# Expert routing table of the first round built by TensorE instead of through DRAM, and a new order of products and weight loads

**Profiler page.** One profiled execution on the slowest core, in us unless ns is written; L12 is line 12 of the kernel. 1 busy time (PEld: TensorE's weight loads), 2 busy tenths in 40 slices (PEclk: granted clock), 3 DMA queues, 4 the chain that ended last, 5 costly groups with the idle time before them and its releaser, 6 DMA issues.

```text
span 1419.8 us, 15632 instructions
## 1 busy us (share of the span) xinstructions
PE 1136.0 (80%) x6430; PEld 581.2 (41%) x6430; DVE 370.4 (26%) x842; ACT 282.5 (20%) x584; POOL 159.9 (11%) x197
## 2 busy tenths in 40 slices
PE   5999999997989981977777748988896378777881
PEld 3444445664988441322222214464344222222220
DVE  2511220345666212111111122039512111111114
ACT  4111211217011230111111113026423011111113
POOL 0000000353600003111111000000000311111100
PEclk9999999999999995899998979999898598888995
DMA  9111100000005116699999965032003189999985
GB/s 374 63 60 59 61 0 0 0 1 1 4 4 198 80 53 253 234 415 407 400 406 387 393 270 218 0 140 117 1 30 144 50 332 401 400 399 412 402 330 195
DMA packets 27734, 273.13 MB, mean 192 GB/s; under 512 B 7632, under 2 KB 8656, under 8 KB 17744
## 3 DMA queue, kind: packets, MB, share of 16 engines
q1 hardware_dynamic: 17936, 255.33, 43.9%
q0 software_dynamic: 9728, 16.81, 3.3%
HBM read 265.68 MB, written 23.21 MB: 203 GB/s over the span
## 4 chain that ended last, share of the span: by engine, by line
PE 62%; DMA 21%; DVE 8%; ACT 4%; issue 2%; POOL 2%; SPq 1%; DVEq 0%; POOLq 0%; ACTq 0%
DMA arena<-w_gu_dram 18%; PE bank L566 14%; PE bank L854 11%; PE bank L805 8%; PE bank L978 5%; PE bank L862 5%; PE bank L649 4%; PE bank L607 2%; PE bank L614 2%; DVE arena L1688 2%; PE bank L888 1%; PE bank L550 1%; PE bank L509 1%; PE bank L796 1%; PE bank L982 1%
## 5 line engine op out<-in xcount | busy, mean ns | idle before, releaser
L854 PE MATMUL bank<-arena 128*64 128x512 f32 x1024 | 262.2, 671 | 106.5 <-DMA arena<-w_gu_dram 102.8
L854 PEld LDWEIGHTS bank<-arena 128*64 128x64 f32 x1024 | 84.8, 154 | 281.4 <-issue 233.4
L566 PE MATMUL bank<-arena 128*128 128x512 f32 x448 | 194.7, 593 | 0.8 <-ACT arena L1070 0.8
L566 PEld LDWEIGHTS bank<-arena 128*128 128x128 f32 x448 | 84.6, 190 | 108.0 <-issue 106.9
L862 PE MATMUL bank<-arena 128*64 128x512 f32 x512 | 116.9, 598 | 2.2 <-ACT arena L1204 2.2
L805 PE MATMUL bank<-arena 128*128 128x512 f32 x256 | 112.7, 594 | 0.7 <-ACT arena L1282 0.7
L1612 DVE TENSOR_TENSOR arena<-arena,bank 128x256 f32<-128x256 f32 x32 | 13.5, 421 | 358.1 <-ACT arena L1200 358.1
L1200 ACT ACTIVATE arena<-bank 128x256 f32<-128x256 f32 x32 | 12.3, 384 | 345.4 <-PE bank L854 345.4
L805 PEld LDWEIGHTS bank<-arena 128*128 128x128 f32 x256 | 47.5, 190 | 56.3 <-issue 54.7
L978 PE MATMUL bank<-arena 128*128 128x512 f32 x160 | 68.9, 593 | 0.7 <-ACT arena L1070 0.7
L1783 POOL DMA_INDIRECT tab_dram<-arena,rowi x16 | 15.5, 970 | 447.0 <-DVE rowi L1596 442.7
(11 more groups left out here) (245 smaller groups left out, 1258.9 us busy)
## 6 DMA issues: line engine op xcount, KB each, us to landing
arena<-w_gu_dram SPq DMA_DIRECT2D x32, 4096.0 KB, 19.1
arena<-w_dn_dram SPq DMA_DIRECT2D x32, 2048.0 KB, 8.3
arena<-w_in_dram SPq DMA_DIRECT2D x7, 2048.0 KB, 7.8
arena<-w_out_dram SPq DMA_DIRECT2D x2, 4096.0 KB, 20.2
arena<-yk_dram SPq DMA_DIRECT2D x16, 512.0 KB, 7.2
arena<-w_qkv_dram SPq DMA_DIRECT2D x3, 2048.0 KB, 13.5
h_dram<-arena SPq DMA_DIRECT2D x8, 512.0 KB, 2.6
arena<-mconst_dram SPq DMA_DIRECT2D x1, 3072.0 KB, 19.4
```

Of the source, the lines that this page charges most:

```text
L566: i = mm(pb[m % 4][:, :], wchunk[c % 3][:, k, (m % 4) * P:(m % 4 + 1) * P], HT[:, k, :], start=(k == 0), stop=(k == KT - 1))
L854: i = mm(out[cols, :], xT[:, k, cols], w[:, h, k, :], start=(k == 0), stop=(k == KT - 1))
```

**Old kernel.**

| | us |
|---|---|
| median of 3 runs | 1431.56 (1431.16 to 1433.17) |
| the profiled execution | 1421.57 |
| its span, first to last instruction | 1419.8 |
| PE busy | 1136.0 (80%) |
| DVE, ACT, POOL busy | 370.4, 282.5, 159.9 |
| mean granted TensorE clock | 0.903 of full speed |
| experts of layer 0, first gate/up to last down | 570.15 to 832.6 |
| experts of layer 1, the same | 1129.2 to 1388.8 |

**Task.**

```
g_logit = (t @ w_group);   g_sel = top_k(g_logit, 1);   p_sel = softmax(g_logit)[g_sel]
e_sel   = (t @ w_expert).reshape(T, 4, 8)[g_sel];   top_v, top_i = top_k(e_sel, 2)
comb    = p_sel * one_hot(g_sel) * sum(softmax(top_v) * one_hot(top_i))
hg      = silu(t @ w_gate[g]) * (t @ w_up[g]);   out += (hg * comb) @ w_down[g]      # for each group g
```

**Change tried.**

- **Table of the first round.** DVE makes three more tensors: `tok_of` (the token's number plus one where its one-hot is set), `rank_of` (one-hot by rank, whose sum is the rank) and `slot_of` (a one-hot of the rank over 64 slots). PE multiplies `slot_of` by `tok_of` in 16 calls, each with 64 columns of weights and 16 of moving data, summed over the eight (choice, token tile) parts. The result in PSUM is the first round's table, transposed already: 128 slots by 16 pairs. DVE turns it into the lists for these 16 columns. Six instructions on 16 columns take the place of five on 128.
- **The table in DRAM stays**, for the later rounds. Its eight indirect stores now come on POOL behind the first four gathers, and its load is issued by POOL too. PE transposes it after pair 3, and DVE makes the other columns' lists then (`later_slots`). The largest count moves to another bank and behind the lists.
- **First gathers** take their indices from `gat_i` and not from a copy of one column.
- **Order of products.** In `four` the order on PE becomes: gate/up of e, transposes of x of e+1, transposes of the product of e, down of e. ACT and DVE follow.
- **Gate/up weights** load as two DMAs of 2 MB, each with the rows k 0 to 3 or 4 to 7 of both experts: two pieces of 8 KB for each partition. Each half has a semaphore, and PE waits for the second half only after the products of the first.

```diff
+            def load_gate_up(j, src):
+                src = src.rearrange("p (h k n) -> p h k n", h=2, k=KT)
+                for c in range(2):
+                    ks = slice(4 * c, 4 * c + 4)
+                    sp.dma_start(gu[j][:, :, ks, :], src[:, :, ks, :]).then_inc(w_gs[j][c], 16)
...
-                sp.wait_ge(r_sc, 128 * (L + 1))
-                sp.dma_start(tab_sb, tab_dram[L][:, :]).then_inc(r_val, 16)
...
-                        sp.dma_start(gu[j], g_src).then_inc(w_gs[j], 16)
+                        load_gate_up(j, g_src)
...
# PE
+                i.then_inc(r_rk, 1)
                 for u in range(NT):
-                    i = mm(pb[3][:, NT * NEXP:(NT + 1) * NEXP], ones, oh[:, 2, u, :], start=(u == 0), stop=(u == NT - 1))
+                    i = mm(pb[5][:, 0:NEXP], ones, oh[:, 2, u, :], start=(u == 0), stop=(u == NT - 1))
                 i.then_inc(r_rk, 1)
-                pe.wait_ge(r_val, 16 * (L + 1))
-                tr(pb[4][:, 0:P], tab_sb, ident).then_inc(r_tt, 1)
-                pe.wait_ge(r_fl, L + 1)
+                pe.wait_ge(r_oh, 2 * L + 2)
+                for n in range(2 * NT):
+                    for h in range(2):
+                        i = mm(pb[4][CAP * h:CAP * h + CAP, 0:NPAIR], slot_of[:, n, :], tok_of[:, n, h:NEXP:2],
+                               start=(n == 0), stop=(n == 2 * NT - 1))
+                i.then_inc(r_tt, 1)
+                pe.wait_ge(r_fl, 2 * L + 1)
...
-                    pe.wait_ge(w_gs[j % 2], (e - j % 2) * 8 + (16 + 8 * B))
...
-                    gate_up_products(pb[2 + j % 2], xgT[j % 2], gu[j % 2]).then_inc(e_GU, 1)
+                    for c in range(2):
+                        pe.wait_ge(w_gs[j % 2][c], (e - j % 2) * 8 + (16 + 8 * B))
+                        i = gate_up_products(pb[2 + j % 2], xgT[j % 2], gu[j % 2], range(4 * c, 4 * c + 4))
+                    i.then_inc(e_GU, 1)
...
                         gate_up(e, j)
-                        if not (first and j == 0):
-                            act_transposes(e - 1, (j - 1) % 4)
                         if not (last and j == 3):
                             transposes(e + 1, (j + 1) % 4)
-                        if not (first and j == 0):
-                            down(e - 1, (j - 1) % 4)
+                        act_transposes(e, j)
+                        down(e, j)
...
-                four(0, first=True)
+                four(0)
+                pe.wait_ge(r_val, 16 * (L + 1))
+                tr(pb[7][:, 0:P], tab_sb, ident).then_inc(r_tt, 1)
...
# DVE
+                pair_of = oh[:, 0:2, :, :]
+                v.tensor_tensor(tok_of, pair_of.rearrange("p k t e -> p (k t) e"), bc(token1, [P, 2 * NT, NEXP], 2), ALU.mult)
-                dve.wait_ge(r_rk, L + 1)
+                dve.wait_ge(r_rk, 2 * L + 1)
...
+                link(v.tensor_tensor(rank_of, pair_of, bc(rps, [P, 2, NT, NEXP], 1), ALU.mult))
+                link(v.tensor_reduce(rowf[:, :, :], rank_of, AXX, ALU.add))
+                rows = rowf.rearrange("p k t -> p (k t)")
+                v.tensor_tensor(slot_of, bc(rows, [P, 2 * NT, CAP], 2), bc(slot_row, [P, 2 * NT, CAP], 1),
+                                ALU.is_equal).then_inc(r_oh, 1)
...
+                dve.wait_ge(r_tt, 2 * L + 1)
+                link(v.tensor_scalar(tab_val[:, first], pb[4][:, first], 0.0, NOROW + 1.0, ALU.is_equal, ALU.mult))
+                link(v.scalar_tensor_tensor(tab_val[:, first], pb[4][:, first], -1.0, tab_val[:, first], ALU.add, ALU.add))
+                ids(first).then_inc(r_fl, 1)
...
# POOL
                 for j in range(4):
-                    g_.tensor_copy(gcur[:, j:j + 1], gat_i[:, j:j + 1]).then_inc(e_cg, 1)
-                    pool.wait_ge(e_cg, B + j + 1)
-                    gather(j, j, gcur[:, j:j + 1])
+                    gather(j, j, gat_i[:, j:j + 1])
+                pool.wait_ge(tab_init, 32)
+                pool.wait_ge(r_row, L + 1)
+                for k in range(2):
+                    for t in range(NT):
+                        g_.indirect_dma_start(table, bass.IndirectOffsetOnAxis(rowi[:, k, t:t + 1], 0),
+                                              tokid[:, k * NT + t:k * NT + t + 1], None).then_inc(r_sc, 16)
+                pool.wait_ge(r_sc, 128 * (L + 1))
+                g_.dma_start(tab_sb, tab_dram[L][:, :]).then_inc(r_val, 16)
```

More of the change, by code:

```diff
@@ L50, in persistent_constants @@
     c[:, 492:492 + ROUNDS - 1] = CAP * np.arange(1, ROUNDS)[None, :]
+    c[:, 936:1000] = np.arange(CAP)[None, :]
+    for n in range(2 * NT):
+        c[:, 1000 + n] = n * P + r + 1
     c[:, 512:640] = r[:, None] // CHUNK == r[None, :] // CHUNK
@@ L285, in trunk_program @@
         rt_ge = rt[:, 1312:1312 + 8 * (ROUNDS - 1)].rearrange("p (n r) -> p n r", n=8)
+        slot_of = units(88).rearrange("p (n s) -> p n s", n=2 * NT)
+        tok_of = units(89)[:, 0:256].rearrange("p (n e) -> p n e", n=2 * NT)
+        rank_of = units(89)[:, 256:512].rearrange("p (k t e) -> p k t e", k=2, t=NT)
         coef = sb("coef", [P, 8, NT])
@@ L359, in trunk_program @@
         r_sc, r_hd = sem("ids_scattered"), sem("h_stored")
-        w_gs, w_ds = sems("gate_up_loaded", 2), sems("down_loaded", 2)
+        w_gs, w_ds = [sems(f"gate_up_loaded{j}_", 2) for j in range(2)], sems("down_loaded", 2)
         e_xg = sems("expert_gathered", 4)
@@ L848, in _, with gate_up_products @@
             out_proj(0, mixer_output)
-            def gate_up_products(out, xT, w):
-                for k in range(KT):
+            def gate_up_products(out, xT, w, ks=range(KT)):
+                for k in ks:
                     for h in range(2):
@@ L915, in down, with four @@
                     down_products(actT[j % 2], dn[j % 2]).then_inc(e_D, 1)
-                def four(i, first=False, last=False):
+                def four(i, last=False):
                     for j in range(4):
@@ L1189, in moe @@
                 B = NPAIR * L
[L1190 removed]
+                act.wait_ge(r_fl, 2 * L + 1)
                 def xT_copy(e, j):
@@ L1215, in four @@
                         silu(e, j)
-                        if not (first and j == 0):
-                            actT_copy(e - 1, (j - 1) % 4)
                         if not (last and j == 3):
                             xT_copy(e + 1, (j + 1) % 4)
-                        if not (first and j == 0):
-                            y_copy(e - 1, (j - 1) % 4)
+                        actT_copy(e, j)
+                        y_copy(e, j)
                 xT_copy(0, 0)
-                four(0, first=True)
+                four(0)
                 with act.Fori(1, NPAIR // 4 - 1) as i:
@@ L1596, in moe, with later_slots @@
                 v.tensor_copy(rowi[:, :, :], rtmp[:, 0:2, :]).then_inc(r_row, 1)
[L1598 to L1603, removed]
+                dve.wait_ge(r_rk, 2 * L + 2)
+                link(v.tensor_reduce(cmax[:, :], pb[5][:, 0:NEXP], AXX, ALU.max))
+                v.tensor_copy(flags[L][:, :], cmax[:, :])
+                def later_slots():
+                    dve.wait_ge(r_tt, 2 * L + 2)
+                    link(v.tensor_copy(tab_val[:, later], pb[7][:, later]))
+                    ids(later).then_inc(r_fl, 1)
                 B = NPAIR * L
@@ L1625, in four @@
                             xT_copy(e + 1, (j + 1) % 4)
-                        if not (first and j == 0):
-                            y_copy(e - 1, (j - 1) % 4)
+                        y_copy(e, j)
                 xT_copy(0, 0)
-                four(0, first=True)
+                four(0)
+                later_slots()
                 with dve.Fori(1, NPAIR // 4 - 1) as i:
@@ L1778, in moe @@
                 table = tab_dram[L][:, :].rearrange("a (b o) -> (a b) o", o=1)
[L1779 to L1784, removed]
                 pool.wait_ge(r_hd, 16 * NT * (L + 1))
-                pool.wait_ge(r_fl, L + 1)
+                pool.wait_ge(r_fl, 2 * L + 1)
                 def gather(e, j, idx):
```

48 lines of the change are left out of this document (24 added, 24 removed).

**Effect.** The edit saved 4.0% of the run time.

The changed kernel takes 1373.07 us, the median of 4 runs (1372.39 to 1375.52), against 1431.36 (1421.84 to 1433.17) for the kernel before on the same chip: ratio 0.960, 95% interval 0.957 to 0.963. Forecast were 1379 and 0.963. The profiled execution took 1372.55, 49.0 less than that of before (1421.57); the forecast for it was 53 less.

The account below looks back on a forecast made before the run. It took weight transfers to bound the expert stages. Table 2 x 12.1, stream 8.7 + 7.3 and tail 2 x 6.8, less 1, sum to 52.8 us, so 1431.6 - 53 = 1379 us; range 1359 to 1404.

Parts of the forecast that it names:

- The bound: Expert stages: PE waits for gate/up weights; DMA busy 0.97 at 402 GB/s, next gate/up load queued behind the wait for down.
- The table: Routing, first rank product to first gather: 10.9 us against 22.99, so 12.1 us less in each layer.
- term of 5.2 us for the 32 products: Table's new PE products: 0.16 us each, from a row also moving 16 columns; bounds 1.0 and 7.6 us.
- POOL 0.86: Routing: POOL's first gather starts 0.86 us after DVE's last list, as in the kernel before.
- The gather against the preloads: Layer 0's first gather now meets the end of the preloads, costing 0 to 1 us.
- The stream: Expert weights, first load's issue to last landing: 227.6 us at 415 GB/s, 8.7 us less in layer 0, 7.3 in layer 1.
- The tail: After the last half of gate/up weights lands: 9.5 us against 16.3, so 6.8 us less in each layer.
- B: Rival: the weight stream gains nothing and stays at 402 GB/s; table and tail remain, 1393 us; chance 0.13.
- C: Rival: PE becomes the bound through its lower clock in the expert stages, 1473 us at half; chance 0.04.
- D: Rival: table's products and lists are slow and preloads hold the gather, 1389 us; chance 0.70 together with the forecast.
- A: Rival: gate/up halves do not overlap or 8 KB pieces are slow, 1413 or 1427 us; chance 0.11.
- The median: Whole kernel: profiled execution 1369 us, median 1379, letting the median stay 10 us above the profiled execution.

Follow-up runs that it names:

- late preload: Changed kernel with layer 0's load of the down weights of pair 1 waiting for the first transposes of x: 1371.6 us (0.959).
- later sets: Both kernels run again unchanged: the changed kernel 1369.4 us (0.958), the kernel before 1433.6 us.

**Why the prediction was right.**

- **The bound** (transfers, held back by a gate/up load behind the other pair's down product) was right, and is shown by the queue experiment: one load with its wait moved, nothing else, and the share rose from 0.97 to 1.01.
- **The table**: forecast 12.1 us less to the first gather, measured 15.5 and 15.2. The step that was off is the term of 5.2 us for the 32 products, which took 1.90, or 0.059 each. The row I went by moves 16 columns too, but with 128 columns of weights; here the matmuls of the two halves of 64 columns start in pairs, 7 ns apart, and run side by side. The other terms held: DVE 1.7 (546.44 to 548.03, 1.6), the lists 1.2 (550.03 to 551.12, 1.1), POOL 0.86 (0.88). The stores and the load that moved behind the gathers let the gather of pair 4 go out 18.3 us after the first, where 20 was forecast.
- **The gather against the preloads**: forecast 0 to 1 us, measured 3.0 in layer 0, none in layer 1 (3.3 us). The late preload shows the cause. It took 3.0 of the 3.3 us that the products gave in that layer.
- **The stream**: forecast 227.6 us from the first issue to the last landing; in layer 0 571.01 to 799.60, 228.6, in layer 1 229.7. Right, but by two errors. The rate was 423 where I took 415 with 0.2 us a load for pieces; 92.5 MB at 423 are 218.7. Left out was that loads queued behind the last piece are in part moved before it has landed: when the last gate/up weights had landed, the windows from 800 on show some 1.5 MB still to come, of the 4.5 MB queued behind them (down weights, a scatter, qkv). The other 3 MB, 7 us, had been moved ahead of the last piece. With 1.9 for the first load that makes 227.6. The window from 571.01 to 799.60 bears it out: 419 GB/s, 95.8 MB and not 92.5. In layer 1 it is 415 GB/s, 95.3 MB; there only 2.4 MB stood behind, so a part is gathers and scatters, which came to 7.0 and 7.3 MB of packets of 4 KB in the two layers where I had 6.6. That the 16 engines do not run level would explain both this and the share that falls over 10 us; it was not measured engine by engine.
- **The tail**: forecast 9.5, measured 9.3 and 9.9.
- **Rivals**: B is out (423 at share 1.01). C is out: granted clock 0.98 in the stream, PE's longest wait for weights there (600 to 800 us) 2.4 us. D is out: the products and lists took less than forecast, and of its price only the 3.0 us of layer 0's gather came. A is real in small: 8 KB pieces cost 3.1 us a layer against 32 KB, 0.22 a load where I took 0.2, and no second half paid a fixed cost. The Trainium skill's fit of 2.0 us plus bytes / 436e3 for one DMA (DMA: Bandwidth & Descriptors, anatomy of a DMA; fitted on DMAs that GpSimd issues), paid in full by every load, would have made the halves 28 us a layer dearer. For loads queued by SP the trace does not agree, since 423 GB/s leave no room for it.
- **The median**: forecast 1379, measured 1373, by two errors of opposite sign. For the profiled execution I said 1369, and it was 1372.6: the stages gave 53.9 us, and 4.3 were lost ahead of the routing, where PE was busy 498.4 us for 493.6 with the same matmuls. The failed step is that the 10 us between profiled execution and median would stay: the changed kernel's profiled execution lies 0.5 below its median. The two profiles of before are 12.6 us apart, 6.9 of it in the expert stages, and 6.1 of these are first and last gate/up products at a lower granted clock. In the changed kernel half of the last gate/up lies ahead of the last landing, and the other half took 3.65 us, its time at the full clock, in both layers of both profiled executions. Against the second profile of before the change gains 31.1 + 29.8 = 60.9 us in the stages; the medians show 58.3 and, with the later sets, 60.9. This rests on two profiles of each kernel. The better forecast would have asked which execution the profile had caught, and what in it varies.

The parts do not add: 31 (table) and 35 (order) are 66, together with whole loads they bring 57. On the full stream the table brings 22. The stages say the same: against the second profile of before 33.2 and 34.7 for the parts, 59.1 for both, 8.8 too many, 6.4 of them in layer 0. There each of the three kernels has its last gate/up at 7.09 us where that profile has 9.8, so that 2.7 are counted twice. The rest is open; with runs from 1399 to 1411 for the table alone, spread may be a part of it.

**What to carry to other kernels.**

Where transfers bound a stage and their share is just below 1, look at the issuing queue: find the wait that stands ahead of a load and does not concern it. Moving one load with its wait gave what reordering three engines gave. And when a profiled execution is faster than the median of the runs, ask where the difference sits before carrying it through a forecast: here a second profile put half of it at single matmul groups that met a lower granted clock, part of which the change took out of the path.

**What was not expected of the hardware.**

- 32 float32 matmuls with 64 columns of weights and 16 moving, in pairs on both column halves, took 1.90 us at a granted clock of 0.50; the 8 count products with 128 columns of weights and 32 moving take the same 1.90.
- A gather of 128 rows took 7.1 us, from its issue to PE's first use, with 2 MB of loads still in flight, and 4.1 when the last of these loads was held back.
- The packet's own cost was seen even at 8 KB: 311, 611 and 1213 ns for 8, 16 and 32 KB. The Trainium skill (DMA: Bandwidth & Descriptors, why small descriptors are slow) names a fixed cost for each packet and calls joining packets to spread it worth it only for pieces of 256 B or less. Here, between pieces of 8 KB and rows of 32 KB, it came to 3 us in the 247 from first gate/up to last down, small but in sight.
